# The hand-over from stick-breaking attention to its output projection: order of tile loads, tile cuts and the first output unit

**Trace summary.** The page is one execution under the profiler, slowest core; times in us unless marked ns, Lnnn a source line. Parts: engine busy times, 40 slices in busy tenths (PEclk is TensorE's granted clock), DMA queues, the critical chain, the costliest instruction groups (busy, mean ns, idle before and its releaser), DMA issues.

```text
span 2677.3 us, 36196 instructions
## 1 busy us (share of the span) xinstructions
PE 2578.8 (96%) x13680; PEld 2161.3 (81%) x13680; DVE 1438.9 (54%) x1742; ACT 957.2 (36%) x1513; POOL 149.3 (6%) x152
## 2 busy tenths in 40 slices
PE   6999999999999999999999998999999999999999
PEld 4999998778788878888899886666687888778887
DVE  5436434447867655555532552777357656544442
ACT  5436222113544431112211232677425544411110
POOL 0000000000000000000000001666100000000000
PEclk9999999999999999999989998899999999999999
DMA  7331422223244474342222244565313332632311
GB/s 276 104 109 42 159 93 86 79 86 135 99 161 138 161 282 165 128 162 87 102 80 85 91 154 130 116 133 118 126 44 119 125 121 98 232 129 99 106 51 71
DMA packets 104778, 326.67 MB, mean 122 GB/s; under 512 B 10336, under 2 KB 26720, under 8 KB 100704
## 3 DMA queue, kind: packets, MB, share of 16 engines
q1 hardware_dynamic: 104672, 325.18, 36.2%
HBM read 253.84 MB, written 71.30 MB: 121 GB/s over the span
## 4 chain that ended last, share of the span: by engine, by line
PE 83%; DVE 7%; DMA 4%; ACT 3%; issue 2%; POOL 1%; SPq 1%; ACTq 0%; DVEq 0%; POOLq 0%
PE PS L1827 20%; PE PS L1829 20%; PE PS L1828 20%; PE PS L1931 5%; PE PS L1933 5%; PE PS L1932 5%; DVE KEEP L1749 2%; PE PS L2229 1%; PE PS L2242 1%; DMA RAW<-in_wt 1%; PE PS L2210 1%; ACT PS L1141 1%; PE PS L2166 1%; DMA MODRAW<-in_modw 1%; PE PS L2211 1%
## 5 line engine op out<-in xcount | busy, mean ns | idle before, releaser
L1424 DVE SCALAR_TENSOR_TENSOR X<-PS,MODV,X 128x1024 f32<-128x1024 f32 x148 | 190.0, 1284 | 420.0 <-PE PS L1829 412.1
L1827 PE MATMUL PS<-HID_HI,W_HI 128*128 128x512 f32 x1024 | 401.4, 392 | 10.0 <-DVE X L1424 7.2
L1829 PE MATMUL PS<-HID_HI,W_LO 128*128 128x512 f32 x1024 | 399.7, 390 | 0.0
L1828 PE MATMUL PS<-HID_LO,W_HI 128*128 128x512 f32 x1024 | 399.5, 390 | 0.0
L387 ACT ACTIVATE W_HI<-RAW 128x1024 fp32r<-128x1024 f32 x146 | 152.0, 1055 | 601.4 <-PE PS L1829 503.7
L1931 PE MATMUL PS<-W_HI,H_HI 128*128 128x256 f32 x1216 | 349.2, 287 | 5.8 <-DVE H_LO L1262 5.5
L1932 PE MATMUL PS<-W_HI,H_LO 128*128 128x256 f32 x1216 | 346.8, 285 | 0.0
L1933 PE MATMUL PS<-W_LO,H_HI 128*128 128x256 f32 x1216 | 346.6, 285 | 0.0
L1931 PEld LDWEIGHTS PS<-W_HI,H_HI 128*128 128x128 f32 x1216 | 236.0, 194 | 9.2 <-DVE H_LO L1262 7.7
L1827 PEld LDWEIGHTS PS<-HID_HI,W_HI 128*128 128x128 f32 x1024 | 193.0, 188 | 55.1 <-issue 7.8
L1932 PEld LDWEIGHTS PS<-W_HI,H_LO 128*128 128x128 f32 x1216 | 236.2, 194 | 0.3 <-issue 0.2
(11 more groups left out here) (200 smaller groups left out, 4466.5 us busy)
## 6 DMA issues: line engine op xcount, KB each, us to landing
RAW<-in_wt SPq DMA_DIRECT2D x208, 512.0 KB, 3.6
MODRAW<-in_modw SPq DMA_DIRECT2D x96, 512.0 KB, 3.7
HRAW<-hid_scratch SPq DMA_DIRECT2D x14, 2048.0 KB, 9.5
hid_scratch<-TN SPq DMA_DIRECT2D x60, 256.0 KB, 2.7
hid_scratch<-SCR SPq DMA_DIRECT2D x56, 256.0 KB, 3.8
x_scratch<-X SPq DMA_DIRECT2D x3, 4096.0 KB, 12.0
X<-x_scratch SPq DMA_DIRECT2D x6, 2048.0 KB, 10.2
QK<-qk_scratch SPq DMA_DIRECT2D x16, 768.0 KB, 6.3
```

The lines of the kernel that those rows point to most:

```text
L1424: dve.scalar_tensor_tensor(X[:, k, :], flat(acc(u % 2)), MODV[:, gate + k:gate + k + 1], X[:, k, :], ALU.mult, ALU.add).then_inc(sem["acc_ ...
L1827: pe.matmul(dst, w_hi, m_hi, start=first, stop=False)
L1828: pe.matmul(dst, w_hi, m_lo, start=False, stop=False)
L1829: return pe.matmul(dst, w_lo, m_hi, start=False, stop=last)
```

**Old kernel.**

- median of 3 runs: 2681.55 us (2681.38 to 2681.96)
- the profiled execution: 2679.27 us, span 2677.3 us
- mean granted TensorE clock: 0.986
- TensorE matmuls busy: 2578.8 us, 96% of the span
- VectorE busy: 1438.9 us, 54%
- ScalarE busy: 957.2 us, 36%
- GpSimd busy: 149.3 us, 6%

**Reference program.**

```
o = stick_breaking(q, k_shared, v_shared)          # 16 heads of 64; weights A[t, s] for s < t
    # between = reverse cumulative sum of log_sigmoid(-z); A = exp(log_sigmoid(z) + between); o = A @ v
y = o.transpose(0, 2, 1, 3).reshape(B, S, D) @ b_w_out[j]
x = x + g1[:, None, :] * y
# then RMSNorm, modulation, and the squared-ReLU MLP
```

**Patch.** SyncE asks for output tiles T_O + 2 and T_O + 3 ahead of the first half of X. The cuts of T_O and T_O + 1 come after steps 2 and 3 of the first of the two last phases instead of steps 4 and 6 (high part; the low part one step later), that of T_O + 2 at step 2 of the second phase instead of step 8 of the first. The first output unit is written out as `first_o`, and its first token half stands ahead of the last two weighted sums.

```diff
@@ SyncE
             load_raw(sp, Count(T_O + 1))
+            load_raw(sp, Count(T_O + 2))
             sp.wait_ge(sem["z_full"], HEADS * STEPS)
+            load_raw(sp, Count(T_O + 3))
             sp.dma_start(X[:, 0:4, :], XD[:, 0:4, :]).then_inc(sem["x_back"], 16)
-            load_raw(sp, Count(T_O + 2))
-            load_raw(sp, Count(T_O + 3))
@@ ScalarE, phase
-                    if h.c >= HEADS and s in (4, 6, 8) and par == 0:
-                        cut_hi(act, Count(T_O + s // 2 - 2))
+                    if h.c >= HEADS and s in (2, 3) and par == 0:
+                        cut_hi(act, Count(T_O + s - 2))
+                    if h.c >= HEADS and s == 2 and par == 1:
+                        cut_hi(act, Count(T_O + 2))
@@ VectorE, phase
-                    if h.c >= HEADS and s in (5, 7, 9) and par == 0:
-                        cut_lo(dve, Count(T_O + s // 2 - 2))
+                    if h.c >= HEADS and s in (3, 4) and par == 0:
+                        cut_lo(dve, Count(T_O + s - 3))
+                    if h.c >= HEADS and s == 3 and par == 1:
+                        cut_lo(dve, Count(T_O + 2))
@@ TensorE
+            def first_o(half):
+                s, sl = T_O % RING, half_of(half)
+                if half == 0:
+                    pe.wait_ge(sem["w_lo"], tiles_cut(Count(T_O)).v)
+                    pe.wait_ge(sem["acc_free"], freed(U_O - 1))
+                    pe.wait_ge(sem["scanned"], HEADS * KT)
+                for k in range(8):
+                    if k == 7:
+                        pe.wait_ge(sem["o_lo"], 2 * KT - 1 + half)
+                    mm = three(PS[:, 2 * (U_O % 2) + half, :], W_HI[:, k, s * P:(s + 1) * P],
+                               W_LO[:, k, s * P:(s + 1) * P], OT_HI[:, k, sl], OT_LO[:, k, sl], k == 0, k == 7)
+                if half:
+                    mm.then_inc(sem["acc_full"], 1)
+
+            first_o(0)
             weigh(Count(KT - 1), STEPS - 2, 1)
             weigh(Count(KT - 1), STEPS - 1, 1)
-            pe.wait_ge(sem["o_lo"], 2 * KT)
+            first_o(1)
...
-            for j in range(4):
+            for j in range(1, 4):
                 wide_unit(Count(T_O + j), Count(U_O + j), OT_HI, OT_LO)
```

**Effect.** The edit hardly moved the run time (-0.26%).

| | before | after |
|---|---|---|
| median | 2681.20 us (16 runs, 2679.28 to 2683.14) | 2674.85 us (16 runs, 2669.17 to 2679.25) |
| ratio, with its 95% interval | | 0.9974 (0.9967 to 0.9982) |
| profiled execution: time, span | 2679.27, 2677.3 us | 2675.90, 2674.0 us |
| mean granted clock of it | 0.986 | 0.986 |

The medians differ by 6.35 us; the interval of the ratio is 4.8 to 8.8 us (0.0018 and 0.0033 of 2681.2). The forecast was 4.5 us and 2677.0 us, with a range down to 2675.2 us.

The account below looks back on a forecast made before the run. TensorE was taken to bound this end of attention except in two gaps; 3.9 + 1.2 - 1.9 - 0.3 + 1.5 + 0.1 = 4.5 us off 2681.55 us gave 2677.0 us, range 2675.2 to 2680.0 us.

Parts of the forecast that it names:

- The stall and its clock: Last head pair's turns: the idling over the third output tile goes, 3.9 us, and the slow clock after it, 1.2 us.
- the 0.3 us set aside for the third cut: Last head pair's turns: the third tile's cut, made half a head later, lands among shorter turns and costs 0.3 us.
- Its 1.2 us for the clock: After the first gap: granted clock no longer falls to 0.50 for about 3 us, worth about 1.2 us.
- The early cuts: First head's turns: the first two tiles, cut back to back after one copy each, make TensorE wait about 1.9 us.
- The hand-over: Last weighted sums to output units: half a unit ahead hides the output cut, 1.5 us; last copies' wait, 0.1 us.
- everything behind is a full TensorE, so the gain passes to the end: Behind the hand-over: TensorE stays full, so the whole 4.5 us comes off the kernel's time.
- The way to the other side: Early and late cuts starve TensorE until its clock falls: about 6 us more, 2683 us; slower by over 0.2% had 0.05.

**Why the prediction missed: the mechanism held, the size fell short.**

**Main cause.** The changed stretch, from the first turn of the last head pair that GpSimd releases to VectorE's first add of an output unit, became 4.80 us shorter in the profile (36.44 to 31.64 us) and 4.88 us in a second one: the stall for the third output tile and the slow clock behind it went (5.0 us), the hand-over pause went (1.5 us), and the early cuts gave 1.7 us back. The remaining 1.5 us or so of the 6.35 us between the medians lie outside the stretch.

**The stall and its clock, forecast 3.9 + 1.2 - 0.3 = 4.8 us, measured 5.0 us.** ScalarE had waited 4.50 us for a tile queued behind the 2 MB return of X. With only the requests reordered, that wait was 1.94 us, TensorE idled 0.96 instead of 3.53 us, its granted clock stayed at 1.00, and the stretch was 3.72 us shorter. The rest of the stall needs the later third cut as well. With the whole change but the first two cuts at their old steps, TensorE waited for no copy at all, so the 0.3 us set aside for the third cut was not needed. Up to the same turns it took 12.15 us instead of 17.13: 4.98 us, of which 3.5 are TensorE's idling and most of the rest the slow clock. The forecast had read the 3.77 us for which the weight loads idled, and taken 3.9; the matmuls had idled 3.53 us. Its 1.2 us for the clock was some 0.2 us too small. That these errors nearly cancel is luck.

**The early cuts, forecast 1.9 us lost, measured 1.7.** The first cut came on before its tile had landed (0.72 us of waiting), and two cuts of 1.06 us with one copy between them left TensorE idle for 1.52 us. With these two cuts put back the stretch lost another 1.67 us, and the kernel ran at 2672.28 us where before took 2680.60 us on that chip. This part of the change is a cost; the rest pays for it.

**The hand-over, forecast 1.6 us, measured 1.5.** With only the half unit changed, that is, the first token half of the first output unit moved ahead of the last two sums, the stretch was 1.49 us shorter. With the rest of the change and not this, the pause of 1.4 us for the output cut was back.

**The step that failed: "everything behind is a full TensorE, so the gain passes to the end", and with it the range.** It counted one fall of the clock, the one in the stretch, and put the rest of the kernel at no difference. TensorE pauses behind the stretch too, for up to 2.6 us at a time, and there the clock falls to its 1.2 GHz level in some executions and not in others. Behind the stretch the kernel took 756.3 to 756.5 us in the five traces with a fall at the pause near 2343 us, the kernel before among them, and 754.5 to 754.7 us in the three without it: the change, twice, and the half unit alone. So one such fall was worth 1.8 us. (From 2344 us of before the windows show the clock at 0.50 for 3.4 us, and 4 matmuls per us instead of 6.) In the traces of before and after it makes up 1.7 us on top of the 4.80 us. The stretch's own gain did reach the end: with the fall in both, the part behind was the same to 0.3 us.

Single runs of the one changed kernel span 2669.17 to 2679.25 us, and the part ahead of the stretch, where no code differs, took 1882.1 to 1887.6 us in the traces. The Trainium skill (TensorE: Matmul & The Clock Gate, "What's actually happening") says that the monitor behind the clock gate runs free of the kernel's start, so that where it acts varies from run to run; the traces agree, as behind the same wait of 2.5 us near 2046 us the clock fell in one of two traces of the kernel without the half unit and stayed up in the other. I gave 1.8 us of room below the forecast, which is one such fall. A further 0.35 us is the base: I subtracted from 2681.55 us, the median of 3 runs, and 16 runs gave 2681.20 us. That is as much as the result lies below the range.

**Is the extra gain chance?** Perhaps not all of it, but these runs do not settle it. In the table "loads" is the order of the requests, "cuts" the steps of the tile cuts, "cuts put back" the whole change but the first two cuts at their old steps, "loads and cuts" the whole change but the half unit:

| kernel | stretch, less than before | median, under before | mean clock, over before's |
|---|---|---|---|
| the change | 4.80 us | 6.35 us | before's not recorded |
| the change, second chip | 4.88 us | 6.4 us | 0.0011 |
| cuts put back | 6.47 us | 8.3 us | 0.0013 |
| half unit alone | 1.49 us | 2.85 us | 0.0004 |
| loads alone | 3.72 us | 4.2 us | 0.0005 |
| loads and cuts | 3.55 us | 3.9 us | 0.0008 |
| loads and cuts, second chip | 3.10 us | 2.0 us | 0.0006 |

The four rows with the half unit gained 1.4 to 1.9 us more than their stretch; the three without it, -1.1 to 0.5 us. One fall less is 0.0006 of mean clock (3.4 us times a half, over 2675 us), which is about what the rows without the half unit show for the stall's own fall. The change on the second chip and the version with the cuts put back show about one more fall gone, and the half unit alone 0.0004 where its stretch loses none. But each of these clock differences has a standard error of 0.0003 to 0.0004, as much as half a fall or more. That the extra gain goes with the half unit, and that it is clock, is what the rows suggest together; no single one shows it. In the traces the fall near 2343 us is missing in three of four with the half unit and present in all four without, which is too few to exclude chance. The kernel with the cuts put back has the largest extra gain, and yet its trace has this fall and its profiled execution (2672.74 us) is close to its median, so there the fall does not explain it. Why the half unit should spare a fall was not tried. That it moves all later pauses to another moment is a guess; a pad of the same length behind the unit would test it. Row by row the intervals still allow for the stretch alone (for the change, 4.8 to 8.8 us, at its very edge).

**The way to the other side**, that the early and late cuts starve TensorE until its clock falls there too, was not taken: the new idling of 1.52 us brought no fall of the clock, 1.00 in the windows behind it.

**What to carry to other kernels.**

A small load that an in-order chain waits for goes ahead of the bulk load that nobody needs yet. When a side task is moved earlier, look at whether its data has landed and how many copies it pushes aside: two cuts with one copy between them cost 1.7 us of TensorE here, while the same two with two copies between them, or one among shorter turns, cost nothing. For a gain of a few microseconds, compare the changed stretch in both traces, compare the parts ahead of it and behind it as well, and keep a range wide enough for two or three clock falls either way.

**What the hardware showed that was not expected.**

A fall of the granted clock did not need a long pause. It came behind TensorE pauses of 3.5 and 2.4 us in the kernel before and of 1.8 us in the second run of the version without the half unit. It stayed away behind one of 2.5 us in the kernel before (below), one of 2.3 us in the second run of the change and one of 0.96 us with only the requests reordered. So in these traces the length of a pause alone does not tell whether the clock falls.

A fall can also cost nothing. At the start of the last MLP, what TensorE waited for in the kernel before, from 2044 to 2066 us, and in the kernel after, from 2042 to 2064 us:

```profile
PE PS L1827 <- ACT HP L1029: 2.5, 1, 2.5
PE PS L1827 <- ACT TN L1029: 1.4, 1, 1.4
```

```profile
PE PS L1831 <- ACT HP L1029: 2.5, 1, 2.5
```

Behind the shared 2.5 us wait the clock fell only in the kernel after (windows, first of before, then of after):

```profile
2050.00:2051.00 1.00, 1.00 (x7) 0.78 (x5) 1.00 (x2) 1.00 (x3) 0.00 (x0) 1.00 0.73 273
```

```profile
2049.00:2050.00 1.00, 1.00 (x4) 0.81 (x3) 1.00 (x1) 1.00 (x3) 0.00 (x0) 0.50 0.04 12
```

TensorE was then slower and no longer had to wait 1.4 us for ScalarE: the fall filled a wait. The part behind the stretch bears this out. Of the five traces with the fall near 2343 us, two have this earlier fall and three do not, and all five took 756.3 to 756.5 us.
